# Decoder trunk on 8 cores: issue order of key, state and weight transfers around the sample's phase

### What does this kernel compute?

```python
h = rmsnorm(x, ln1_g)
u, q, fp, i, g, qx = split(h @ w_in)
o_pool, new_pool = pool_mixer(u, pool_hist, ...)
o_hgrn, new_S = hgrn2_mixer(q, fp, i, g, S0, lb, onorm_g)   # S_t = diag(f_t) S_{t-1} + k_t v_t^T, o_t = S_t^T q_t
o_x = softmax(qx @ mem_k.T / 8) @ mem_v                       # 4 heads, 256 memory tokens
x = x + concat([o_pool, o_hgrn, o_x]) @ w_out
h = rmsnorm(x, ln2_g)
a, b = split(h @ w_up)
x = x + (gelu(causal_conv3(a)) * b) @ w_down
y = rmsnorm(x, lnf_g)
```

### What does the change do?

GpSimd's order: all four first old-state groups are loaded ahead of the keys; key group k + 4 is issued ahead of old-state group k + 4 (before, key group k + 3 came behind it); the first two value groups are issued later. SyncE's order: the load of rows (0, 3) for the second norm goes ahead of the store of output rows (2, 3); w_up blocks 6 and 7, the sample's residual rows, the final norm's gains and w_down blocks 7, 8 and 0 are issued between the stores of new states and no longer ahead of the first.

```diff
--- before.py
+++ after.py
@@ -1595,25 +1595,28 @@
                     k = 4 * t + s
                     for n in range(17 * k // 12, 17 * (k + 1) // 12):
                         pool_cast(n)
-            pool_s0(0)
-            pool_s0(1)
+            for i in range(4):
+                pool_s0(i)
             pool_keys(0)
             pool_keys(1)
-            pool_values(0)
-            pool_values(1)
-            pool_s0(2)
-            pool_s0(3)
             pool_s0b(0)
+            pool_keys(2)
             pool_s0b(1)
-            for k in range(14):
-                if k < 6:
-                    pool_keys(k + 2)
-                pool_s0b(k + 2)
+            pool_keys(3)
+            pool_s0b(2)
+            for k in range(13):
+
+                if k < 4:
+                    pool_keys(k + 4)
+                if k < 12:
+                    pool_s0(k + 4)
+                pool_s0b(k + 3)
+                if k == 4:
+                    pool_values(0)
+                    pool_values(1)
                 if 7 <= k <= 9:
                     pool_values(2 * k - 12)
                     pool_values(2 * k - 11)
-                if k < 12:
-                    pool_s0(k + 4)
 
 
         rows_of = lambda d, t, s: d[t * 512 + s * 128:t * 512 + (s + 1) * 128, :]
@@ -1710,10 +1713,11 @@
                 sp_x1(t - 1, 0)
                 sp_xr(t - 1, 3)
                 for s in range(1, 4):
+                    if (t, s) == (3, 3):
+                        sp_xn('n2', 0, 3)
                     sp_x1(t - 1, s)
             for s in range(3):
                 sp_xr(3, s)
-            sp_xn('n2', 0, 3)
             sp_xr(3, 3)
             sp.wait_ge(pp_set(1))
             sp.e.dma_start(out=o_pool_p[:, :], in_=ppo[0:15, :]).then_inc(d_opp.tick(0), 16)
@@ -1729,17 +1733,23 @@
                     sp_up(s + 1)
             sp_up(4)
             sp.wait_ge(mixh_set(3, 3)); sp.wait_ge(o_mm(3, 3)); sp.wait_ge(z_mm(3, 3))
-            for r in range(5, 8):
-                sp_up(r)
-            sp.wait_ge(o_mm(3, 3)); sp.wait_ge(scan_set(3, 3))
-            sp.e.dma_start(out=gf[:], in_=lnf.partition_broadcast(128)).then_inc(d_gf.tick(0), 16)
-            sp_xr(4, 0)
-            sp.wait_ge(hb_set('n2', 0, 3)); sp.wait_ge(x1_out[0](3, 3))
-            sp_dn(7)
-            sp_dn(8)
-            sp.wait_ge(decay_set(4, 3))
-            sp_dn(0)
+            sp_up(5)
             for i in range(16):
+
+                if i in (2, 4):
+                    sp_up(5 + i // 2)
+                if i == 5:
+                    sp_xr(4, 0)
+                if i == 6:
+                    sp.wait_ge(o_mm(3, 3)); sp.wait_ge(scan_set(3, 3))
+                    sp.e.dma_start(out=gf[:], in_=lnf.partition_broadcast(128)).then_inc(d_gf.tick(0), 16)
+                if i == 7:
+                    sp.wait_ge(hb_set('n2', 0, 3)); sp.wait_ge(x1_out[0](3, 3))
+                    sp_dn(7)
+                    sp_dn(8)
+                if i == 8:
+                    sp.wait_ge(decay_set(4, 3))
+                    sp_dn(0)
                 if i == 9:
                     sp.wait_ge(spo_set(1))
                     sp.e.dma_start(out=o_pool_s.rearrange("(h b) r c -> (b r) h c", h=2), in_=sp_tok[:]).then_inc(d_ops.tick(0), 16)
```

### What does the profiler show before the change?

One profiled execution on the slowest core, in us unless ns is written; L12 is line 12 of the kernel. 1 busy time (PEld: TensorE's weight loads), 2 busy tenths in 40 slices (PEclk: granted clock), 3 DMA queues, 4 the chain that ended last, 5 costly groups with the idle time before them and its releaser, 6 DMA issues.

```text
span 978.5 us, 14466 instructions; the slowest of 8 cores (965.3 to 978.5 us)
## 1 busy us (share of the span) xinstructions
PE 830.2 (85%) x4812; PEld 407.3 (42%) x4812; DVE 527.8 (54%) x995; ACT 461.2 (47%) x744; POOL 84.2 (9%) x108
## 2 busy tenths in 40 slices
PE   2886598798788864838889899999999999998996
PEld 1343244343433452414444444444444444444662
DVE  2353655755755643434576346664466635666453
ACT  5287468557648633314344444634346513331351
POOL 3004020101000011124530000000000000000000
PEclk9999599898989977968999999999999999999998
DMA  7979999999999997973467332000411014000012
GB/s 146 212 104 169 147 128 147 145 191 133 166 187 119 152 193 257 286 220 108 119 207 257 149 129 87 23 22 22 157 38 44 1 44 129 1 1 2 2 66 101
DMA packets 73065, 117.66 MB, mean 120 GB/s; under 512 B 3911, under 2 KB 50646, under 8 KB 71552
## 3 DMA queue, kind: packets, MB, share of 16 engines
q0 software_dynamic: 44144, 38.31, 32.1%
q1 hardware_dynamic: 28848, 78.43, 25.4%
HBM read 123.19 MB, written 44.95 MB: 172 GB/s over the span
## 4 chain that ended last, share of the span: by engine, by line
PE 55%; DMA 17%; DVE 10%; ACT 9%; issue 7%; POOL 0%; DVEq 0%; SPq 0%; ACTq 0%; POOLq 0%
PE ps L701 16%; PE ps L664 12%; PE ps L668 10%; PE ps L330 7%; DMA sb_win<-w_in 5%; PE ps L471 4%; DMA x_d<-sb_xr 3%; DMA o_hgrn_s<-sb_S0f 2%; PE ps L681 2%; DMA sb_xr<-x_tok 2%; ACT sb_cbuf L1015 2%; DVE sb_cbuf L1409 2%; DVE sb_mT L1393 1%; DMA sb_xn<-x_tok 1%; DMA sb_xn<-x_d 1%
## 5 line engine op out<-in xcount | busy, mean ns | idle before, releaser
L664 PE MATMUL ps<-sb_hT,sb_wup 128*128 128x512 bf16 x704 | 172.3, 389 | 3.0 <-DVE sb_hT L1108 1.7
L668 PE MATMUL ps<-sb_hT,sb_wup 128*128 128x512 bf16 x704 | 168.2, 382 | 0.7 <-DVE sb_mT L1393 0.7
L1015 ACT ACTIVATE sb_cbuf<-ps,sb_prm 128x512 f32<-128x512 f32 x88 | 68.3, 776 | 195.0 <-DVE sb_mT L1393 99.7
L701 PE MATMUL ps<-sb_wdn,sb_mT 128*128 128x512 bf16 x704 | 155.0, 379 | 0.0
L330 PE MATMUL ps<-sb_hT,sb_win 128*128 128x512 bf16 x512 | 123.1, 405 | 15.4 <-DVE sb_hT L1108 9.6
L668 PEld LDWEIGHTS ps<-sb_hT,sb_wup 128*128 128x128 bf16 x704 | 69.4, 99 | 87.1 <-issue 6.8
L664 PEld LDWEIGHTS ps<-sb_hT,sb_wup 128*128 128x128 bf16 x704 | 68.7, 99 | 85.5 <-issue 9.0
L701 PEld LDWEIGHTS ps<-sb_wdn,sb_mT 128*128 128x128 bf16 x704 | 68.3, 98 | 79.3 <-issue 0.2
L330 PEld LDWEIGHTS ps<-sb_hT,sb_win 128*128 128x128 bf16 x512 | 52.2, 103 | 84.8 <-issue 32.5
L1411 DVE SCALAR_TENSOR_TENSOR sb_cbuf<-ps,sb_prm,sb_cbuf 128x510 f32<-128x510 f32 x88 | 65.9, 749 | 9.2
L471 PE MATMUL ps<-sb_wout,sb_mixT 128*128 128x512 bf16 x256 | 68.1, 419 | 1.3 <-DVE sb_xr L1240 1.0
(11 more groups left out here) (243 smaller groups left out, 1015.3 us busy)
## 6 DMA issues: line engine op xcount, KB each, us to landing
up_d<-w_up POOLq DMA_DIRECT2D x22, 512.0 KB, 74.8
sb_wup<-up_d SPq DMA_DIRECT2D x11, 1024.0 KB, 13.4
sb_xd<-x_d SPq DMA_DIRECT2D x17, 512.0 KB, 3.5
y_tok<-sb_xd SPq DMA_DIRECT2D x17, 512.0 KB, 2.7
sb_xn<-x_tok SPq DMA_DIRECT2D x16, 512.0 KB, 12.3
sb_xr<-x_tok SPq DMA_DIRECT2D x16, 512.0 KB, 15.5
x_d<-sb_xr SPq DMA_DIRECT2D x16, 512.0 KB, 11.9
sb_xm<-x_d SPq DMA_DIRECT2D x12, 512.0 KB, 3.9
```

What stands on the lines that cost most here:

```text
L664: ins = pe.e.matmul(pa[:, :], lhsT=wup[:, r, kk, o:o + 128], rhs=hT[:, kk, :], start=(kk == 0), stop=(kk == 7))
L668: ins = pe.e.matmul(pb[:, :], lhsT=wup[:, r, kk, 256 + o:256 + o + 128], rhs=hT[:, kk, :], start=(kk == 0), stop=(kk == 7))
L701: ins = pe.e.matmul(p[:, :], lhsT=m, rhs=wdn[:, kk, c * 512:(c + 1) * 512], start=(kk == 0), stop=(kk == 21))
L1015: act.e.activation(out=cbuf[j % 3][:], in_=banks.of('a', t, j)[:, :], func=AF.Identity, scale=cw(2, j), bias=cb(j)).then_inc(c_id.tick(t, ...
```

### How fast was the old version?

| what | value |
|---|---|
| time, median of 3 runs | 979.62 us (979.51 to 982.62) |
| the profiled execution's own time | 979.53 us |
| its span on the slowest core (core 7) | 978.5 us; the cores lie between 965.3 and 978.5 us |
| PE busy | 830.2 us, 85% of the span |
| DVE, ACT, POOL busy | 527.8, 461.2, 84.2 us |
| DMA | 117.66 MB on the core's queues |

### Did it help?

New time over old: 0.9869, so faster.

The changed kernel took 967.38 us (median of 4 runs, 963.66 to 968.12); the kernel before, run beside it, took 981.12 us (979.51 to 985.1). The ratio is 0.9869, with a 95% interval of 0.9828 to 0.991; the medians lie 13.7 us apart. (The ratios in this document are the recorded ones, with their intervals; they differ a little from the quotient of two medians, here 0.9860.) The profiled execution took 963.66 us, with a span of 962.6 us on core 4, the slowest.

What follows compares the result with a forecast made beforehand. From 370 us on TensorE was taken to bound the kernel, except where late transfers stop it. Gains of 8.9 and 12 us, sum 21, less 4, gave 17 us and so 962.6 us, range 955 to 973 us.

Steps and rivals of the forecast that it cites:

- estimate for the shortened store: First new-state store, 19.97 us long before: predicted to take 8 to 10 us, leaving TensorE a stop of about 3 us.
- the 12 us for the key stop: TensorE's 15.2 us wait for key group 3 disappears; a stop of about 3 us stays at state group 3: 12 us gained.
- The 8.9 us for the early norm load: ScalarE's 8.9 us wait for second-norm rows (0, 3), TensorE behind it, goes when the load is issued before the output-row store.
- The allowance of 4 us: Taken off the 21 us for w_up block 0 due sooner, deferred blocks sharing the later state stores' queue, shorter stops on other cores.
- The way to the other side: First store still 20 us, state group 3's cast stops TensorE, weight blocks lengthen later stores; both gains given back, 981 us.

### Why was the prediction right, and where its terms were off?

The forecast was 962.6 us, 17 us less than before; measured were 967.38 against 981.12 us, 13.7 us less. The direction is right and so is the main mechanism, a shorter first store of new states. One term was mis-sized because a new wait wasn't looked for. The change has three parts: one load for a norm goes earlier in SyncE's queue; weight blocks that stood ahead of the first store of new states go behind it (the deferral); and GpSimd issues keys, old states and values in a new order.

**The main cause is the length of the first store of new states.** Before, it took 19.97 us on core 7 and 18.1 to 20.8 us on all cores; SyncE had issued four w_up blocks of 1,024 KB and five transfers of 512 KB in the 12 us ahead of it; GpSimd waited for it before it issued the next keys, and TensorE waited 15.2 us for those. With the deferral alone, everything else as before, the kernel took 0.9868 of the time before (0.9838 to 0.9898), the same ratio as with the whole change (0.9869), and the stage in which the sample's mixers run between up-projections took 115.2 us, against 127.4 in the trace of the kernel before. With the rest of the change but without the deferral the store took 20.91 us again, and the stage 125.6 us. The two equal ratios were taken on different occasions, and the sums behind them differ: the deferral's 12 us in this stage against 6.7 us in it and 6.9 us in the stretch of the norm. The volume shows in the trace: on core 7 of the kernel before, DMA and TensorE look like this (us; PE busy; granted clock; DMA share; GB/s).

```profile
397.00:420.00 23.00, 19.95 (x144) 0.93 1.00 294
420.00:436.00 16.00, 0.78 (x7) 0.60 0.75 226
436.00:446.00 10.00, 9.22 (x68) 0.61 0.40 127
```

The DMA engines were full when the store was issued at 410.55 us; it landed at 430.52 us, and after 436 us they were busy to 0.40. The Trainium skill, "DMA: Bandwidth & Descriptors", section "Queues, rings and completion order", says that an engine consumes the descriptors of one queue in ring order and takes turns between queues; the traces agree in so far as the first 256 KB store took 18.1 to 20.8 us behind those nine transfers on its own queue, and 5.5 to 10.1 us on six cores of two kernels in which two of the weight blocks and the five smaller transfers came after it. No run here issued the store from another queue, so that turn-taking isn't shown, nor is it whether the order in the queue or the volume in flight made the store long.

**The forecast's estimate for the shortened store, 8 to 10 us, with a stop of 3 us left at the cast of state group 3** (which stands behind that store in GpSimd's program) was right in kind and cautious in size. In the changed kernel GpSimd issues old-state group 4 without any wait at 402.97 us, and the store was issued at 396.10 us, so it took under 6.9 us on core 4; the stop of 3 us that was allowed for doesn't appear on any core. With the deferral left out, where the store stayed long, the stop at that cast did appear, 4.6 to 7.1 us. In the two other kernels with a shortened store whose chains show it, it took up to 10.1 us, so the estimate was not far off.

**The term that was mis-sized is the 12 us for the key stop.** The key stop did go, from 15.2 us to nothing. But the same reorder puts each pair of value loads behind the load of an old-state group, which waits for a store, and behind a cast, which waits for a load; the forecast priced only the keys and the state cast. TensorE lost 11.0 to 12.2 us per core on values, where it had lost 0.2 to 1.5 us before. The stage gained 6.7 us and not 12. The largest of these stops shows how far a queue's order reaches. GpSimd's and SyncE's timelines of core 4 after (start, duration, what, idle before and what ended it):

```profile
453.97 1.26 POOL L1560 DMA_DIRECT2D sb_Vs<-v_d  x2 [1.23 <-PE ps L565]
466.90 0.76 POOL L1567 DMA_DIRECT2D sb_S0f<-shgrn  x1 [11.67 <-DMA o_hgrn_s<-sb_S0f]
...
469.41 1.11 POOL L1560 DMA_DIRECT2D sb_Vs<-v_d  x2
```

```profile
462.64 0.37 SPq L1755 DMA_DIRECT2D o_pool_s<-sb_sp_tok  x1
463.10 4.34 SPq L1762 DMA_DIRECT2D o_hgrn_s<-sb_S0f  x3
```

SyncE holds new-state store 9 until the sample's pool rows are ready at 462.64 us; GpSimd waits 11.67 us for that store, to load old-state group 13; the last values stand behind it, and TensorE waits 7.9 us for them. Before, the last values stood ahead of the old-state load of their round, so GpSimd's wait for the store came behind them (core 7 before):

```profile
490.74 1.11 POOL L1560 DMA_DIRECT2D sb_Vs<-v_d  x2 [4.26 <-PE ps L565]
497.30 0.76 POOL L1567 DMA_DIRECT2D sb_S0f<-shgrn  x1 [5.45 <-DMA o_hgrn_s<-sb_S0f]
```

With the values of these rounds issued ahead of the old states the value wait fell to 2.6 us on the slowest core, the stage to 111.4 us, and the time to 0.9787 of the kernel before (0.9723 to 0.9851). With the new GpSimd order added to the deferral, as it was built, the ratio went from 0.9868 to 0.9948 on one chip, intervals apart: there this part of the change costs time. On another chip the change without this part took 0.9859 (0.9796 to 0.9922), and no difference from the whole change is clear in the time; its stage is 115.1 us against 120.7.

**A stop costs more than its idle time.** In the stretch of 16 us without work the granted clock fell from 0.93 to 0.60, and in the 10 us behind it, with TensorE busy, it was 0.61, that is, for most of the time at the level of 1.2 and not 2.4 GHz (0.50 and 1.00 in the column). The key transposes right after took 1.01 us instead of 0.45. The change trades one long stop for two shorter ones, of 3.75 and 7.87 us on core 4, and each is followed by such a stretch (core 4 after, the same columns):

```profile
453.00:459.00 6.00, 5.66 (x46) 0.54 0.30 99
459.00:473.00 14.00, 5.98 (x66) 0.85 0.49 133
473.00:479.00 6.00, 5.51 (x46) 0.50 0.27 83
```

Both 6 us stretches ran at about half the clock. In windows of 1 or 2 us the clock reads 0.50 for about 8 us of work behind the long stop, and for about 5.5 and 6 us behind the two short ones, so it gave nothing back. The forecast priced no clock.

**The 8.9 us for the early norm load** were near in the traces it was read from: the stretch from the sample's input projection to the first up-projection fell from a median of 37.1 us to 30.2 us, and on core 7 from 41.0 to 30.2 us. But the term isn't a property of the kernel. In the execution before, TensorE's wait for this norm ranged from 3.3 us (cores 1 and 5) to 18.6 us (core 6); in a later execution of the changed kernel, with only this load back in its old place, it was 3.3 us on every core, and with the deferral alone, where the load also stands in its old place, 3.3 us on the four cores read. And alone the early load gave 0.9983 (0.9942 to 1.0023), with waits of 7.9 us for w_up blocks and 21.7 us for keys on the slowest core. How much of the 13.7 us it brought stays open: the stretches of the two first traces say 6.9 us, the experiments anything from nothing to about that.

**The allowance of 4 us** for late w_up blocks, deferred transfers between stores and slower cores was taken for costs that hardly came: waits for w_up blocks came to 1.0 to 1.6 us on the four cores of the changed kernel that have any to speak of. The two gains were booked at 21 us and came to 13.6; by luck the allowance covered 4 of the 7.4 us between.

**The way to the other side**, transfers merely reordered with the store still 20 us long and both gains given back, is what happened in part when the deferral was left out: the store took 20.91 us and the cast stopped TensorE, but the kernel still took 0.9925 of the time before (0.9892 to 0.9957), not more.

### What carries over to other kernels?

When a small store releases a buffer that a whole rotation waits for, look at what its queue issued just ahead of it, here in the last 12 us; moving bulk loads with later deadlines behind it can be the largest part of the gain. When a queue's program order is changed, list for every transfer that moves what the ones now ahead of it wait for, also through a second queue, and not only for the transfer that the change is about. A wait that differs more than fivefold between the cores of one execution, as this norm's did (3.3 to 18.6 us), depends on something that differs between them: don't book it as a gain before it has been seen in other executions.

### What did the runs show of the hardware?

A 256 KB store took 18.1 to 20.8 us on a queue behind four blocks of 1,024 KB and five transfers of 512 KB, and 5.5 to 10.1 us where two of the blocks and the five came after it; with the deferral alone the second store took 2.4 us. Stops of 3.75 us (for values, core 4) and 7.87 us were each followed by about 6 us in which the granted clock was 0.54 and 0.50, and a stop of 15.2 us by 10 us at 0.61: here two short stops cost at least as much clock as one long one. And the same kernel took 981.12, 977.97 and 971.38 us (medians) on three occasions. A wait of 10.0 to 18.6 us for a norm stood on six of its eight cores in one of them, and was 3.3 us in two other kernels that issue that load in the same order (on all eight cores of one, on the four read of the other).
